# A weight ring in a hybrid decoder kernel: two dense units ahead of the output projection, and output units cut by rows

**Trace summary.** One profiled execution on the slowest core, in us unless ns is written; L12 is line 12 of the kernel. 1 busy time (PEld: TensorE's weight loads), 2 busy tenths in 40 slices (PEclk: granted clock), 3 DMA queues, 4 the chain that ended last, 5 costly groups with the idle time before them and its releaser, 6 DMA issues.

```text
span 1776.6 us, 25456 instructions
## 1 busy us (share of the span) xinstructions
PE 1730.5 (97%) x9464; PEld 1448.7 (82%) x9464; DVE 1370.4 (77%) x1627; ACT 1034.5 (58%) x989; POOL 81.3 (5%) x97
## 2 busy tenths in 40 slices
PE   6999999999999999889999999999999999999997
PEld 3878977999978798668888888888888888888886
DVE  2698564554438984678898898898898988988998
ACT  3246423443333544157777777777777777777775
POOL 0112100000011220000000000000000000000000
PEclk8999899999999998989999999999999999999999
DMA  9686019444466520459999999999999999999996
GB/s 384 268 312 233 2 71 363 164 165 166 167 250 270 209 96 7 143 210 358 347 371 339 363 359 355 358 370 337 373 355 347 363 355 352 359 355 362 362 366 260
DMA packets 70186, 499.49 MB, mean 281 GB/s; under 512 B 7968, under 2 KB 8096, under 8 KB 11072
## 3 DMA queue, kind: packets, MB, share of 16 engines
q1 hardware_dynamic: 66528, 481.16, 71.2%
q0 software_dynamic: 3552, 16.87, 2.5%
HBM read 485.95 MB, written 12.05 MB: 280 GB/s over the span
## 4 chain that ended last, share of the span: by engine, by line
PE 91%; DVE 5%; DMA 2%; issue 1%; ACT 0%; SPq 0%; DVEq 0%
PE ps L2222 17%; PE ps L2223 17%; PE ps L2224 17%; PE ps L1681 5%; PE ps L1683 5%; PE ps L1682 5%; PE ps L2026 4%; PE ps L1863 3%; DMA raw<-units 2%; PE ps L1692 2%; PE ps L2199 1%; PE ps L2166 1%; PE ps L1702 1%; DVE yc L1110 1%; PE ps L1772 1%; PE ps L1787 1%
## 5 line engine op out<-in xcount | busy, mean ns | idle before, releaser
L1040 DVE TENSOR_TENSOR wlo<-raw,whi 128x2048 fp32r<-128x2048 f32 x384 | 876.8, 2292 | 180.3 <-ACT whi L666 180.3
L666 ACT ACTIVATE whi<-raw 128x2048 fp32r<-128x2048 f32 x384 | 735.9, 1918 | 251.5 <-PE ps L2224 203.1
L2222 PE MATMUL ps<-whi,ht_hi 128*128 128x512 f32 x896 | 355.5, 397 | 1.7 <-DVE ht_lo L1585 1.7
L2223 PE MATMUL ps<-wlo,ht_hi 128*128 128x512 f32 x896 | 349.4, 390 | 0.0
L2224 PE MATMUL ps<-whi,ht_lo 128*128 128x512 f32 x896 | 349.3, 390 | 0.0
L2224 PEld LDWEIGHTS ps<-whi,ht_lo 128*128 128x128 f32 x896 | 168.2, 188 | 35.9
L2222 PEld LDWEIGHTS ps<-whi,ht_hi 128*128 128x128 f32 x896 | 168.3, 188 | 34.9 <-issue 1.9
L2223 PEld LDWEIGHTS ps<-wlo,ht_hi 128*128 128x128 f32 x896 | 168.5, 188 | 31.4
L2222 PE MATMUL ps<-whi,at_hi 128*128 128x512 f32 x448 | 175.1, 391 | 0.0
L2223 PE MATMUL ps<-wlo,at_hi 128*128 128x512 f32 x448 | 174.4, 389 | 0.0
L2224 PE MATMUL ps<-whi,at_lo 128*128 128x512 f32 x448 | 174.4, 389 | 0.0
(11 more groups left out here) (347 smaller groups left out, 2031.4 us busy)
## 6 DMA issues: line engine op xcount, KB each, us to landing
raw<-units SPq DMA_DIRECT2D x455, 1024.0 KB, 5.9
sst<-gdn_in POOLq DMA_DIRECT2D x8, 512.0 KB, 6.1
gdns_out<-sst POOLq DMA_DIRECT2D x8, 512.0 KB, 6.6
qst_out<-qpad POOLq DMA_DIRECT2D x2, 1890.0 KB, 9.0
cst_out<-cpad POOLq DMA_DIRECT2D x2, 1116.0 KB, 11.1
x<-x_in SPq DMA_DIRECT2D x1, 1152.0 KB, 9.1
y_out<-hf SPq DMA_DIRECT2D x2, 576.0 KB, 2.9
con<-const_in SPq DMA_DIRECT2D x1, 1141.5 KB, 18.8
```

The source lines that it names most:

```text
L666: act.activation(whi[s % NSPLIT][:, :], raw[u % NRAW][:, :], ACT.Copy).then_inc(hi_split, 1)
L1040: dve.tensor_tensor(wlo[s % NSPLIT][:, :], raw[unit_of(s) % NRAW][:, :], whi[s % NSPLIT][:, :].bitcast(F32), ALU.subtract).then_inc(lo_spl ...
L2222: mm(ps[:, bank, :], a_hi[:, a], whi[u % NSPLIT][:, w], start=(first and i == 0), stop=False)
L2223: mm(ps[:, bank, :], a_hi[:, a], wlo[u % NSPLIT][:, w], start=False, stop=False)
```

**Starting point.**

- time, median of 3 runs: 1775.49 us (1774.6 to 1776.69)
- the profiled execution: its own time, its span: 1778.42 us, 1776.6 us
- busy share of the span: PE 97%, PEld 82%, DVE 77%, ACT 58%, POOL 5%
- DMA: 499.49 MB, mean 281 GB/s
- chain that ended last: PE 91%, DVE 5%, DMA 2%, issue 1%
- granted PE clock, share of full speed, 200 to 240 us: 0.79
- granted PE clock, 282 to 292 us: 0.66
- DMA share and rate, 240 to 255 us: 0.00, 0 GB/s
- DMA share and rate, 274 to 282 us: 1.01, 426 GB/s
- DMA share and rate, 300 to 320 us: 0.63, 230 GB/s

**Computes.**

```python
for layer in range(2):
    shift1, scale1, gate1, shift2, scale2, gate2 = split(silu(c) @ w_ada[layer] + b_ada[layer])
    h = rms_norm(x, g_norm1[layer]) * (1 + scale1) + shift1
    qkv_in, z, b_raw, a_raw, glu_u, glu_g = split(h @ w_in[layer])
    o_a, buf_a, s_a = gdn_mixer(qkv_in, z, b_raw, a_raw, ...)        # 4 heads x 128
    o_b, buf_b = conformer_conv(glu_u, glu_g, ...)                   # 512 channels
    x = x + gate1 * (concatenate([o_a, o_b]) @ w_out[layer])         # w_out: 1024 x 1024
    h = rms_norm(x, g_norm2[layer]) * (1 + scale2) + shift2
    x = x + gate2 * (swiglu(h) if layer == 0 else moe_swiglu(h))     # dense 2816; top 2 of 8 experts, 3584
return rms_norm(x, g_final), states
```

**Change tried.** The first two units of the dense layer come ahead of the four output units in the sequence of the ring. An output unit now holds four column tiles of one half of the rows: the first two units the convolution's, the last two the heads'. The host's layout is unchanged, so such a unit is gathered by two DMAs from two stored units, with a semaphore each. A unit of the convolution's rows is free after four of `conf_part`'s products, one of the heads' after two pairs of `project_out`. Both layers use the new units; only layer 0 has the dense units ahead.

```diff
+    if _l == 0:
+        SEQUENCE += [("up", 0, _i) for _i in range(LEAD)]
     SEQUENCE += [("out", _l, _i) for _i in range(N_OUT)]
     if _l == 0:
-        SEQUENCE += [("up", 0, _i) for _i in range(LEAD)] + sum((ada_pair_keys(*p) for p in ADA_NORM[1]), [])
+        SEQUENCE += sum((ada_pair_keys(*p) for p in ADA_NORM[1]), [])
...
-OUT_AT = {LANDS["out", l, i]: N_OUT * l + i for l in range(DEPTH) for i in range(N_OUT)}
+
+OUT_CONF, OUT_GDN = range(2), range(2, 4)
+CONF_AT = {LANDS["out", l, i]: KD * l + 4 * (i + 1) for l in range(DEPTH) for i in OUT_CONF}
+OUT_AT = {LANDS["out", l, i]: N_OUT * l + 2 * (i - 1) for l in range(DEPTH) for i in OUT_GDN}
+
+
+def out_unit(d, conf):
+    return (OUT_CONF if conf else OUT_GDN)[d // 4]
...
+        out_first = [sem(f"out_first{i}") for i in range(N_OUT)]
...
+                elif not first and before in CONF_AT:
+                    sp.wait_ge(conf_done, CONF_AT[before])
                 elif not first and before in OUT_AT:
-                    sp.wait_ge(out_used, OUT_AT[before] + 1)
+                    sp.wait_ge(out_used, OUT_AT[before])
                 elif not first:
                     sp.wait_ge(lo_split, later(SPLIT_AT[before] + 1 if before < U_MOE else before - MOE_SHIFT + 1, it, per))
+                if it is None and u < U_MOE and SEQUENCE[u][0] == "out":
+                    _, l, i = SEQUENCE[u]
+                    for j, landed_ in enumerate((out_first[i], raw_in[u % NRAW])):
+                        half = units[U_OUT[l] + 2 * (i % 2) + j].rearrange("p (s c n) -> p s c n", s=2, c=2)
+                        sp.dma_start(raw[u % NRAW][:, 1024 * j:1024 * (j + 1)].rearrange("p (s n) -> p s n", s=2),
+                                     half[:, :, 1 if i in OUT_CONF else 0]).then_inc(landed_, 16)
+                    return
...
             def out_half(l, d, bank, conf):
-                u, s = LANDS["out", l, d // 2], d % 2
+                u = LANDS["out", l, out_unit(d, conf)]
+                pe.wait_ge(out_first[out_unit(d, conf)], 16 * (l + 1))
                 pe.wait_ge(raw_in[u % NRAW], 16 * (u // NRAW + 1))
                 for k in range(4):
-                    w = slice((s * KD + 4 * conf + k) * P, (s * KD + 4 * conf + k + 1) * P)
+                    w = slice((d % 4 * 4 + k) * P, (d % 4 * 4 + k + 1) * P)
```

**Effect.** The edit hardly moved the run time (-0.45%).

| | before | after |
|---|---|---|
| time, median of 13 runs | 1774.6 us (1770.35 to 1931.77) | 1765.89 us (1761.38 to 1771.27) |
| ratio | | 0.9955, interval 0.9939 to 0.9971 |
| profiled execution: its own time, its span | 1778.42, 1776.6 us | 1764.47, 1762.7 us |
| busy share PE, PEld, DVE, ACT | 97, 82, 77, 58% | 98, 82, 78, 59% |
| end of the norm's products (start of the first modulation product) to the first dense tile, layer 0 | 17.76 us | 11.24 us |

The ratio amounts to 8.0 us of 1774.6 (5.1 to 10.8); it is taken from fast runs alone, without the one of 1931.77 us, so it isn't quite the 8.7 us between the two medians.

A forecast was written before the change was run, and what follows sets the result against it. The prediction took the tensor engine as held by weight landings before layer 0's dense layer: 273.6 + 12.8 = about 286.2 us against 291.5, a 5.3 us gain. It forecast 1770.2 us, between 1766.8 and 1774.3.

The forecast's parts named there:

- The tensor engine is held there by landings: From layer 0's output projection to the dense layer: waits of 11.56 us on a unit's DMA, from 270.94 us.
- The first four units land before the norm ends: Modulation units behind layer 0's projection: four take slots freed early, landing before the norm's matmuls end at 273.6 us.
- The last units land in time: Last four modulation units land by about 282 us; then 11.7 us products, 0.6 row copy, about 0.5 waiting remain.
- The low halves of the activations don't hold the dense stage: Start of layer 0's dense stage: the low halves end at 283.9 us, before the forecast start of about 286.2.
- The gain is 291.5 - 286.2 = 5.3 us, and the dense stage carries it to the end: First up-projection tile, layer 0: starts at about 286.2 instead of 291.5 us; the matmul-filled dense stage passes on 5.3 us.
- Two of the early units come by the order, two by the cut: First four modulation units: two take the split dense units' slots, the second free at 242.8 us, two the convolution rows' (about 251).
- Layer 1's early expert units bring nothing: Layer 1, projection to experts: two early units gain nothing, as the router's work stands between and the ring fills meanwhile.
- The strongest way to slower, another stretch of low clock from 200 to 240 us: Steadier matmuls draw another 40 us at clock 0.79, costing 8.4 us, giving 1778.6 us; chance of slower 0.06.

The follow-up runs named there:

- the second set: The kernel before, unchanged, run beside the last two experiments (waits filled with extra products; the kernel before again): 1773.32 us, 17 executions.

**Why the prediction missed the size.**

The change makes the kernel 8.0 us faster (1774.6 to 1765.89 us, ratio 0.9955, interval 0.9939 to 0.9971), where 5.3 us were forecast. The main cause is that the eight modulation units behind layer 0's output projection land earlier, because the first four take buffers that come free during the mixer: two of dense units that are already split, two of the convolution's rows. With the loads of the first four held back to their old release points, and all else of the change in place, the time was 1774.78 us, that of before (ratio 1.0003). With the order of the units alone changed it was 1766.07 us (0.9952, interval 0.9931 to 0.9973), with the output units cut by rows alone 1767.92 us (0.9965, 0.9946 to 0.9984). Either edit alone lets two of the four go out early, and their gains don't add up: by time the runs can't tell either from both together.

All traces, in us: the stretch from the end of the second norm's products in layer 0 to the first dense tile, and from there to the next norm (the dense stage):

| kernel | stretch | dense stage | sum | clock falls |
|---|---|---|---|---|
| before | 17.76 | 213.11 | 230.87 | yes |
| before, second trace | 19.13 | 215.68 | 234.81 | yes |
| change with loads held back | 19.98 | 215.55 | 235.53 | yes |
| before, waits filled | 17.76 | 215.37 | 233.13 | yes |
| cut alone | 16.77 | 215.66 | 232.43 | yes |
| order alone | 11.86 | 213.13 | 224.99 | no |
| cut in layer 0 alone, with the order | 11.23 | 213.11 | 224.34 | no |
| the change | 11.24 | 213.13 | 224.37 | no |

The two traces of before and the one with the loads held back, whose loads go out at the same points, average 233.7 (230.87, 234.81, 235.53); the changed kernel has 224.4. That is 9.4 us, inside the measured 5.1 to 10.8, so nothing beyond these two stretches is needed to explain the gain. The traces of the other two kernels with late units don't fit as well: their sums would make them 8 to 9 us slower than the changed kernel, and they measured 2.0 us (cut alone) and 6.4 us (waits filled).

The mean granted clock of every execution gives a second, rough look. It was 0.9773 in 35 executions of the kernel before, whose spans average 1771.9 us, and 0.9791 in the changed kernel's 13, at 1764.2 us. Span times clock is 1731.6 and 1727.2 us, so of 7.7 us an estimated 4.4 would be there at full clock, and 3.3 come with the higher clock. The split isn't firm: with the order alone (0.9807, 1764.0 us) the same working gives 1.7 and 6.2 us, and a mean over the whole execution doesn't say in which stage the clock was higher.

Point by point:

- *The tensor engine is held there by landings.* Right. Before, the chain of waits lay 11.56 us on a unit's DMA; after, it has none in this stretch.
- *The first four units land before the norm ends.* Right: four units' products (3.64 us) run on behind the norm without a wait, where before it was three and then a wait of 1.20 us; DMA moved 210 GB/s during the mixer where it had moved nothing.
- *The last units land in time, and what is left from the norm on is 12.8 us: 11.7 of products, 0.6 for a row copy, about 0.5 of waiting.* Right in kind, too long: it took 11.24 us, of which 3.64 + 1.92 + 2.11 are the eight units' products and 1.06 + 1.06 + 1.95 the columns (records overlap a little). The added 0.6 us for a row copy and 0.5 for waiting did not show, and columns cost 0.94 to 0.99 us, not 1.06. (273.6 + 12.8 is 286.4, not the 286.2 of the forecast.) The last unit had nothing to spare: it was issued at 266.0 us, took 6.4 us to land, and the products of the last two units took 2.11 us where those of the two before took 1.92.
- *The low halves of the activations don't hold the dense stage.* Right: they ended at 274.25 us, the first tile started at 275.22. That leaves 1 us for anyone who would shorten this stretch further.
- *The gain is 291.5 - 286.2 = 5.3 us, and the dense stage carries it to the end.* This is the step that failed. Against the same trace of before the changed kernel's stretch is 6.5 us shorter (17.76 to 11.24 us), so 1.2 of the missing 2.7 us come from the overlong rest above. Beyond that, the forecast took this one trace's 17.8 us as what before costs, and had the dense stage merely hand the gain on. The traces show two parts. Landing is the first: at full clock the last unit's products started 14.10 us into the stretch (waits filled; 281.93 - 267.83), and 13.83 us in the second trace of before (277.64 - 263.81); after, they start about 8.4 us into it (half way through the products at 271.38). That is 5.4 to 5.7 us. The second part is the clock, which the sum had no term for: in this stretch all five traces with late landings fall from 1.00 to half speed, 1.2 GHz, and none of the three with early ones does. Two column steps then take 3.59 us for 1.95, and the dense stage starts at low clock and lasts 215.4 to 215.7 us for 213.1 in four of those five traces. The first trace of before was the exception, with 213.11: it showed the fall at its cheapest. The granted clock of 0.66 from 282 to 292 us stood in the profile read for the prediction, but no price was put on it.
- *Two of the early units come by the order, two by the cut.* So they do, but two were nearly enough. The order alone left a single wait of 0.59 us and a stretch of 11.86 us; on top of it the cut's early slots gave 0.6 us. The cut alone took 1767.92 us, more gain than its trace (16.77 us) accounts for; this stays open.
- *Layer 1's early expert units bring nothing.* Borne out, as far as the interval reaches: with layer 1 put back alone the time was 1767.14 us (ratio 0.9965, 0.9943 to 0.9987), and the way from the heads' products to the first expert tile is 52.2 to 53.4 us with and without it.
- *The strongest way to slower, another stretch of low clock from 200 to 240 us.* It did not come. The clock there varies by execution: 0.79 over these 40 us in the first trace of before, 0.96 in its second and 0.96 in the changed kernel's.

The Trainium skill, page "TensorE: Matmul & The Clock Gate", section "HAM oscillation — how this bites in real kernels", describes waits for DMA between short groups of matmuls after which the engine goes on at half clock, a cost on top of the waits. The traces agree in that the fall behind the norm came only where units were late, at 0.50 of full speed. They don't show which property of the late stretch brings it on: with 3 us of its waits filled it fell too, and waits, thin products and the stretch's length were not taken apart. Nor is a wait for DMA needed everywhere: from 210 to 220 us, in the mixer, the first trace of before has a granted clock of 0.62 with PE busy all the time.

**What to carry to other kernels.**

In an in-order ring, put units that are copied out at once ahead of those that are held for long: their buffers come free while DMA is idle, and the units behind get a head start. The order alone did it here. Cutting the held units by the time of their use added 0.6 us to the stretch's gain on top of the order; by itself it brought the time to 1767.92 us, and 1766.07 us for the order alone can't be told from that. Where a tensor engine waits for loads between thin products, look at the granted clock of that stretch and of the next, in more than one trace, and put a price on the fall beside the price of the wait.

**What the runs showed of the hardware.**

- The clock's fall behind the norm cost as much as some of the waits: up to 2.6 us in the dense stage alone (215.68 for 213.11 us), and 0.9 us for each unit's products (1.93 for 1.06).
- Six extra products, 3.7 us in all by the trace (1.24 + 0.73 + 1.72), put in the waits left the last unit's products at full clock (1.06 us, for 1.94 in the second trace of before), but the clock fell behind them, and the time was that of before (ratio 0.9995, 0.9975 to 1.0015).
- Executions of the kernel before ranged from 1768.47 to 1783.69 us in 35, with mean clocks of 0.973 to 0.982 in the 17 of the second set: a single trace's span says little about a change of 8 us.
- Two half-unit loads of 2 KB runs in place of one load of 8 KB runs cost nothing visible: the time with them was 1765.89 us in the changed kernel, and 1766.07 us with the order alone, which keeps the 8 KB runs.
